# Conditioning products with the conditions stationary on column quarters, full-precision queries for the first half, and key scores by pairs of heads

## The chip, the core and the metric

One Trainium2 chip, one NeuronCore. The core has TensorE (PE in the profile: matrix products into PSUM, its weight loads shown apart as PEld), VectorE (DVE), ScalarE (ACT), GpSimd (POOL) and SyncE (SP, which here only issues transfers), and 16 DMA engines. The metric is the device time of one launch in microseconds (us).

## The reference, cut to what matters

512 prompt tokens and 8 sample tokens of 1024 numbers pass one layer. `D_MODEL` is 1024, all in float32.

```python
mod = jax.nn.silu(c) @ lp['w_mod'] + lp['b_mod']          # c: 9 conditions, w_mod: 1024 x 6144
sh1, sc1, gt1, sh2, sc2, gt2 = jnp.split(mod, 6, axis=-1)
hn = modulate(rmsnorm(x, lp['g_norm1']), sh1, sc1)        # rows * (1 + sc) + sh
z = hn @ lp['w_in']                                       # xr, gr, q, k, v, gate_r, gate_a
# causal convolution, gated linear recurrence, windowed attention, gated merge -> merged
x1 = x + gt1[:, None, :] * (merged @ lp['w_out'])
h2 = modulate(rmsnorm(x1, lp['g_norm2']), sh2, sc2)
q = (hf @ w_pq).reshape(n, PEER_HEADS, 2, PEER_DHALF)     # hf: the rows of h2; w_pq: 1024 x 2048
s = jnp.einsum('nhsd,hskd->nhsk', q, sub_keys)            # 8 heads x 2 sides x 128 keys
sv, si = lax.top_k(s, PEER_TOPK)                          # 16 of 128 on each side, then 16 of 256 sums
# 128 experts a token: out = sum_e g_e * gelu(h2 . u_tab[e]) * v_tab[e]
x2 = x1 + gt2[:, None, :] * peer(h2, ...)
```

## The kernel before, in words

Rows are kept transposed (features on the 128 partitions, tokens along the free axis). The tokens go in two chunks: chunk 0 has 256 prompt tokens, chunk 1 the other 256 and the 8 samples. Each chunk passes the dense layer; then come the experts of each tile of 128 tokens.

**Weights.** A piece is 128 x 1024 numbers (512 KB), one output block of 128 features. SP loads the pieces in a fixed order into a ring of 8 slots (5 once the experts have begun). Piece number n waits for the product that last read its slot (`PIECE_AFTER`), and SP works its list strictly in order (`load`, `load_until`, `load_while`).

**Products.** `_plan` writes down all 391 products in the order in which TensorE makes them. Each takes one of 6 PSUM banks in turn (`take`), and waits until the bank's last reader has released it. DVE and ACT follow the same list. In chunk 0 most dense products are *split* (`project_split`, L790 to L792): the piece and the rows are each divided into a rounded high part and a rest, and three passes of 128 x 256 replace one in full precision. ACT makes the high part of a piece (L1115) when it reads a certain earlier product (`ROUND_AT`), and POOL makes the rest (L1978); ACT waits for the piece to land before it goes on. Rows are split by ACT (L1139) and DVE (L1480). In chunk 1, and where only full precision is used, `project` (L777) makes 8 matmuls from one piece. A float32 matmul stands in the trace as two records, so a split product has 24 records and a full one 16.

**Conditioning.** `mod` needs 48 pieces of `w_mod`. `modulation(i)` (L800) takes two pieces as the stationary operand, 8 blocks each, and moves the 9 conditions past each block: 16 matmuls of 128 x 9, 32 records. Eight such products stand at the start (four before the first norm, four behind it), five among the `xr` products (the convolution's input), two behind `v`, one ahead of the attention scores, and one in each of the 8 attention steps. DVE adds the bias (L1450).

**From the second norm to the experts, chunk 0.** TensorE sums squares (L806), turns the residual rows `x1` and the rows `h2` into token rows (L928, 16 matmuls of which half are `rowsh`), then makes the 8 query products `pq` 0 to 7, all split, then the key scores of heads 0 to 3 (L941), tile by tile, two heads to a product. The first key product is copied to `stage[0]` (L1319); DVE finds the 16 best keys of head 0 from it (from L1837), and then the first list of expert numbers is ready.

**The experts.** From product `PEER_FROM` on every engine goes in 270 *quarters*. In a quarter POOL issues 2 gathers of `u_tab` rows (128 rows of 4 KB, 512 KB) and some of `v_tab` (L1942), DVE makes the dot products (L1817), ACT the weights, and TensorE adds the `v` rows into `y` (two matmuls of 128 x 512 each, L1082, 4 records). The dense products that are left (the second half of chunk 0's queries, and all of chunk 1) are dealt out over the first 140 quarters by their costs in `COST` (`_limits`): those up to `HALF_WAY` over 120 quarters, the rest over 20. A gather into a row slot waits for the dot product or the sum that last read it, and POOL does its part of the split products in the same queue, between the gathers.

## Time and profile before

| | us |
|---|---|
| median of 3 runs | 2311.34 (2298.8 to 2312.43) |
| profiled execution, its own time | 2307.78 |
| its span | 2306.0 |
| first expert gather issued | 545.3 |
| last expert gather issued | 2282.9 |

The span is what the trace covers, from the first instruction to the last; the profiled execution's own time is 1.8 us longer. A "busy" share says how much of the stretch an engine worked, not that it was the one waited for. Gathers stand on POOL as short issues of about 1 us; the time of their transfers is in the DMA share.

### The profile page before, as it was taken

The page shows a single profiled execution, that of the slowest core. Times are in us where ns is not written, and L with a number is a line of the kernel's source. Part 1 is how long each engine was busy: PE and PEld are TensorE (multiplying, and loading weights), DVE is VectorE, ACT ScalarE, POOL GpSimd, SP SyncE. Part 2 cuts the span into 40 slices and gives each one's busy share as a digit, 9 for nine tenths or more (in the row PEclk, how much of TensorE's full clock was granted, in tenths as well). Part 3 has the DMA queues.
Part 4 walks back from the last instruction along what each step waited for, and adds up shares of the span by engine and source line. Part 5 has one row for each costly group of instructions (what it writes and reads, how often), then busy time and mean ns, then how long its engine had stood idle before and what let it go on. Part 6 is the DMA issues. An engine that isn't in the chain of part 4 may idle for free. (4 is left out here: it accounts for less than half of the span.)

```text
span 2306.0 us, 24412 instructions
## 1 busy us (share of the span) xinstructions
PE 1929.8 (84%) x7430; PEld 1234.3 (54%) x7430; DVE 1286.9 (56%) x3103; ACT 719.3 (31%) x1940; POOL 1328.0 (58%) x1126
## 2 busy tenths in 40 slices
PE   8796899986688768899988698888888888888888
PEld 8795889976555545677756453333333333333333
DVE  1526430525598888776768655555555554555531
ACT  1344452343234445312223333222232222222222
POOL 0323123744445445554755577777777777777773
PEclk8688789998799989989999899999999999999999
DMA  6443434536787868899999999999999999999996
GB/s 224 145 165 110 155 135 158 183 124 215 274 300 296 308 244 287 321 366 340 377 372 344 348 365 397 402 384 392 378 388 407 408 367 377 372 403 399 374 377 249
DMA packets 203026, 705.05 MB, mean 306 GB/s; under 512 B 22633, under 2 KB 32177, under 8 KB 202609
## 3 DMA queue, kind: packets, MB, share of 16 engines
q0 software_dynamic: 149760, 545.33, 62.1%
q1 hardware_dynamic: 53136, 158.16, 19.4%
q8 instruction: 61, 1.00, 0.2%
q14 instruction: 69, 0.56, 0.1%
HBM read 692.84 MB, written 12.64 MB: 306 GB/s over the span
## 5 line engine op out<-in xcount | busy, mean ns | idle before, releaser
L1082 PE MATMUL y<-arena 128*128 128x512 f32 x2080 | 989.5, 613 | 198.2 <-DMA arena<-in_v_tab,pku 139.8
L1817 DVE CUSTOM_DVE_ANT_0 arena<-arena 128x1024 f32<-128x1024 f32 x520 | 629.6, 1232 | 458.3 <-DMA arena<-in_u_tab,pku 439.1
L1942 POOL DMA_INDIRECT arena<-in_u_tab,pku x520 | 574.8, 1105 | 423.2 <-DVE pk L1817 230.2
L1082 PEld LDWEIGHTS y<-arena 128*128 128x128 f32 x2080 | 379.5, 193 | 751.9 <-issue 644.8
L1942 POOL DMA_INDIRECT arena<-in_v_tab,pku x520 | 556.3, 1070 | 165.1 <-issue 120.1
L1978 POOL TENSOR_TENSOR w_lo<-arena,w_hi 128x1024 fp32r<-128x1024 f32 x80 | 193.9, 2428 | 367.3 <-ACT w_hi L1115 367.3
L777 PE MATMUL acc<-arena 128*128 128x264 f32 (+1 forms) x1568 | 367.8, 390 | 5.7 <-DMA arena<-w_xr 5.7
L777 PEld LDWEIGHTS acc<-arena 128*128 128x128 f32 x1568 | 302.0, 193 | 87.3 <-issue 32.7
L790 PE MATMUL acc<-h_hi,w_hi 128*128 128x256 f32 x496 | 157.4, 317 | 30.8 <-POOL w_lo L1978 16.0
L1373 ACT ACTIVATE arena<-const,pk 128x128 f32<-128x128 f32 x520 | 164.9, 388 | 16.3 <-PE acc L777 16.3
L1115 ACT CAST w_hi<-arena 128x1024 fp32r<-128x1024 f32 x80 | 83.6, 1047 | 267.5 <-PE acc L792 92.7
L791 PE MATMUL acc<-h_lo,w_hi 128*128 128x256 f32 x496 | 150.4, 303 | 0.0
L792 PE MATMUL acc<-h_hi,w_lo 128*128 128x256 f32 x496 | 150.0, 302 | 0.0
L790 PEld LDWEIGHTS acc<-h_hi,w_hi 128*128 128x128 f32 x496 | 105.8, 213 | 33.0 <-POOL w_lo L1978 17.1
L800 PEld LDWEIGHTS acc<-small,arena 128*128 128x128 f32 x768 | 117.1, 244 | 10.9 <-issue 10.8
L800 PE MATMUL acc<-small,arena 128*128 128x9 f32 x768 | 116.2, 295 | 7.0 <-DMA arena<-w_mod 7.0
L1361 ACT ACT_TABLE_LOAD x35 | 44.9, 1283 | 239.2 <-issue 200.1
L1361 ACT ACTIVATE pk<-pk 128x8 f32<-128x8 f32 x65 | 13.5, 208 | 299.7 <-issue 288.7
L791 PEld LDWEIGHTS acc<-h_lo,w_hi 128*128 128x128 f32 x496 | 105.6, 213 | 0.6
L792 PEld LDWEIGHTS acc<-h_hi,w_lo 128*128 128x128 f32 x496 | 105.3, 212 | 0.0
L1364 ACT ACTIVATE pk<-pk 128x1 f32<-128x1 f32 x520 | 103.6, 281 | 2.1
L1837 DVE MAX8 pk<-arena 128x8 f32<-128x128 f32 x132 | 38.8, 294 | 114.1 <-DMA arena<-key_rows 78.1
(225 smaller groups left out, 1683.3 us busy)
## 6 DMA issues: line engine op xcount, KB each, us to landing
arena<-w_mod SPq DMA_DIRECT2D x48, 512.0 KB, 4.0
arena<-w_pq SPq DMA_DIRECT2D x32, 512.0 KB, 6.2
arena<-w_xr SPq DMA_DIRECT2D x20, 512.0 KB, 4.6
arena<-w_qk SPq DMA_DIRECT2D x20, 512.0 KB, 4.1
arena<-w_gr SPq DMA_DIRECT2D x20, 512.0 KB, 5.3
arena<-w_rnn SPq DMA_DIRECT2D x16, 640.0 KB, 5.4
arena<-in_u_tab,pku POOLq DMA_INDIRECT x520, 6.7
arena<-in_v_tab,pku POOLq DMA_INDIRECT x520, 6.6
```

The source lines that it names most:

```text
L777: mm = pe.matmul(a[:, 0:n], w[:, k, :], rhs[:, k, 0:n], start=(k == 0), stop=(k == ks - 1))
L790: pe.matmul(a[:, 0:n], w1[:, k, :], hi[k][:, 0:n], start=(k == 0), stop=False)
L791: pe.matmul(a[:, 0:n], w1[:, k, :], lo[k][:, 0:n], start=False, stop=False)
L792: mm = pe.matmul(a[:, 0:n], w2[:, k, :], hi[k][:, 0:n], start=False, stop=(k == DC - 1))
L800: mm = pe.matmul(a[:, c * NCOND:(c + 1) * NCOND], ws[c][:, k, :], cond[:, k, :], start=(k == 0), stop=(k == DC - 1))
L1082: mm = pe.matmul(y[:, h, :], diag[:, s % NDIAG, :], vt_row[j][:, h * 512:(h + 1) * 512], start=first, stop=True, skip_group_check=True)
L1115: act.copy(w_hi[HI_SLOT[piece]], src[:, 0:D]).then_inc(s_hi, 1)
L1364: ins = act.activation(wcol[g % NWEIGHTS][:, j:j + 1], gl[:, j:j + 1], ACT.Copy, scale=gains[:, j:j + 1])
L1373: act.activation(diag[:, s % NDIAG, :], ident if g < GROUPS else cst("selT"), ACT.Copy, scale=wcol[g % NWEIGHTS][:, j:j + 1]).then_inc(s_d ...
L1817: dve.tensor_tensor_reduce(u_row[j], u_row[j], hcur[tile % 2], 1.0, 0.0, ALU.mult, ALU.add, dots[g % 2][:, j:j + 1]).then_inc(s_urd, 1)
L1942: pool.indirect_dma_start(out=row, out_offset=None, in_=table, in_offset=bass.IndirectOffsetOnAxis(ap=idx, axis=0), **more).then_inc(signa ...
L1978: pool.tensor_tensor(lo, ring[PIECE_SLOT[p]][:, 0:D], hi.bitcast(F32), ALU.subtract).then_inc(s_lo, 1)
```

## The change

Three things. **First**, a conditioning product now takes four pieces. The conditions, padded from 9 to 32 columns with zeros (`cond`, a new place in the arena, cleared by DVE), are the stationary operand, and the four pieces move past them in blocks of 128 columns: for each of the 8 blocks of features four matmuls, one for each quarter of TensorE's columns, writing 32 partitions of PSUM each. That is 32 matmuls of 32 x 128 for four pieces. The result lies with conditions on the partitions; ACT copies it to `mrow`, and a later product `modT` transposes it back, from which DVE adds the bias. There are 12 such products and 12 transposes, at the places that the table `MODS` gives. **Second**, the queries of chunk 0 are made in full precision, straight from `h2T` and the piece as it lands; the split of `h2` and of 16 pieces goes. **Third**, the key scores are made after every 4 query products, for two heads, with key pieces half as large; `rowsh` stands behind the first of them. `PEER_FROM` moves accordingly: the experts begin after 4 query products of chunk 0 instead of 8, and in chunk 1 `HALF_WAY` is now the first key product, after 4 query products. Small moves go with it: SP loads the parameters (`par`) behind the first rows instead of behind two pieces, and DVE makes the gains of the second norm behind chunk 0's `rnn` products. ACT now reads the conditioning products, so the rounding of pieces (`ROUND_AT`) may hang on them too: `gr` 1 to 3 are rounded when ACT reads conditioning product 8, ahead of the first scores.

```diff
-SPLIT = ("xr", "gr", "qk", "v", "gate_r", "gate_a", "attn", "out", "pq")
-PIECE_COLS = {"band": 6 * P, "rnn": RC * P}
+SPLIT = ("xr", "gr", "qk", "v", "gate_r", "gate_a", "attn", "out")
+PIECE_COLS = {"band": 6 * P, "rnn": RC * P, "keys": 4 * P}
...
+NMODS = 6 * DC // 4
+MODS = {"first": [("mod", 0), ("mod", 1)], "second": [("mod", 2), ("mod", 3)] + [("modT", i) for i in range(4)],
+        ("xr", 2): [("mod", 4)], ("xr", 4): [("modT", 4)], ("xr", 6): [("mod", 5)], ("xr", 8): [("modT", 5)],
+        ("v", CT - 1): [("mod", 6)], ("band", RC - 1): [("modT", 6), ("mod", 7)], ("turn", QK_THEN[-2]): [("modT", 7)],
+        "scores": [("mod", 8)], ("o", 0): [("modT", 8), ("mod", 9)], ("o", 1): [("modT", 9)],
+        "norm": [("mod", 10), ("mod", 11)], "rows": [("modT", 10), ("modT", 11)]}
...
-        for name in ("rowsx", "rowsh"):
-            for i in range(2 * (CT + ch)):
-                product(ch, name, i, (), 1.0)
-        for q in range(2):
-            for c in range(PH * q, PH * q + PH):
+        mods(ch, "norm")
+        for i in range(2 * (CT + ch)):
+            product(ch, "rowsx", i, (), 1.0)
+        mods(ch, "rows")
+        for pair in range(PH // 2):
+            for c in range(4 * pair, 4 * pair + 4):
                 split(ch, "pq", c)
-            for i in range(2 * (CT + ch)):
-                product(ch, "keys", 2 * (CT + ch) * q + i, (("keys", q),), 0.9)
-            if q == 0:
+            for t in range(CT + ch):
+                product(ch, "keys", (CT + ch) * pair + t, (("keys", pair),), 0.9)
+            for i in range(0 if pair else 2 * (CT + ch)):
+                product(ch, "rowsh", i, (), 1.0)
+            if pair == 1:
...
-KEYS_B = 2 * (CT + 1)
-HALF_WAY = NO[1, "keys", KEYS_B - 1] + 1
+HALF_WAY = NO[1, "keys", 0] + 1
...
             def project_split(ch, name, c, hi, lo, whole):
-                if ch:
+                p = (ch, name, c)
+                if p not in SPLIT_NO:
                     project(ch, name, c, whole)
                     return
...
-            def modulation(i):
-                ws = [await_piece(pe, (0, "mod", 2 * i + c))[:, 0:D].rearrange("p (k m) -> p k m", k=DC) for c in range(2)]
-                a = take(0, "mod", i)
-                for c in range(2):
-                    for k in range(DC):
-                        mm = pe.matmul(a[:, c * NCOND:(c + 1) * NCOND], ws[c][:, k, :], cond[:, k, :], start=(k == 0), stop=(k == DC - 1))
-                mm.then_inc(s_ready, 1)
+            def modulations(ch, place):
+                for what, i in MODS.get(place, ()) if ch == 0 else ():
+                    yield NO[0, what, i]
+                    if what == "mod":
+                        ws = [await_piece(pe, (0, "mod", 4 * i + q))[:, 0:D].rearrange("p (k m) -> p k m", k=DC) for q in range(4)]
+                        a = take(0, "mod", i)
+                        for k in range(DC):
+                            for q in range(4):
+                                mm = pe.matmul(a[32 * q:32 * q + 32, 0:P], cond[:, k, :], ws[q][:, k, :], start=(k == 0), stop=(k == DC - 1))
+                    else:
+                        a = take(0, "modT", i)
+                        await_read(pe, 0, "mod", i)
+                        mm = pe.transpose(a[:, 0:P], mrow[i], ident)
+                    mm.then_inc(s_ready, 1)
...
-                yield NO[ch, "rowsh", 0]
+                yield from modulations(ch, "rows")
+                yield NO[ch, "pq", 0]
                 pe.wait_ge(s_h, ch * 2 * DC + 2 * DC)
-                yield from token_rows(ch, "rowsh", h2T)
...
-                        if c == 0 and ch == 0:
-                            pe.wait_ge(s_norm, 2 * DC)
-                        project_split(ch, "pq", c, h1_hi, h1_lo, h2T)
+                        project(ch, "pq", c, h2T)
```

On TensorE at the start of the program stood before (L800 is `modulation`, L806 the sum of squares, L790 to L792 the first `xr` product):

```order
L800 MATMUL acc<-small,arena 128x9 x64
L806 MATMUL acc<-arena,const 128x256 x8
L800 MATMUL acc<-small,arena 128x9 x64
L790 MATMUL acc<-h_hi,w_hi 128x256
L791 MATMUL acc<-h_lo,w_hi 128x256
L792 MATMUL acc<-h_hi,w_lo 128x256
```

and stands now (L808 is the new conditioning matmul, L812 its transpose, L793 to L795 the first `xr` product):

```order
L808 MATMUL acc<-arena 32x128 x64
L818 MATMUL acc<-arena,const 128x256 x8
L808 MATMUL acc<-arena 32x128 x64
L812 MATMUL acc<-const,arena 128x128 x4
L793 MATMUL acc<-h_hi,w_hi 128x256
L794 MATMUL acc<-h_lo,w_hi 128x256
L795 MATMUL acc<-h_hi,w_lo 128x256
```

128 matmuls of 128 x 9 became 128 of 32 x 128 for 16 pieces, and four transposes follow.

On SP, around the end of chunk 0's residual, the transfers stood before in this order (L578 loads pieces, L648 the rows of chunk 1):

```order
L578 DMA arena<-w_out 128x1024 x6
L643 DMA arena<-in_xT 128x8x256
L578 DMA arena<-w_out 128x1024 x2
L578 DMA arena<-w_pq 128x1024 x8
L648 DMA arena<-in_xT 128x8x264
L652 DMA const<-in_const 128x264 x2
L598 DMA x_rows<-arena 128x512 x4
L578 DMA arena<-w_keys 128x1024
L578 DMA arena<-w_pq 128x1024 x2
```

and stand now (L585 loads pieces, L653 the rows of chunk 1):

```order
L585 DMA arena<-w_out 128x1024 x6
L648 DMA arena<-in_xT 128x8x256
L585 DMA arena<-w_out 128x1024 x2
L585 DMA arena<-w_mod 128x1024 x8
L653 DMA arena<-in_xT 128x8x264
L657 DMA const<-in_const 128x264 x2
L585 DMA arena<-w_pq 128x1024 x4
L585 DMA arena<-w_keys 128x512
L585 DMA arena<-w_pq 128x1024 x2
L605 DMA x_rows<-arena 128x512 x4
L585 DMA arena<-w_pq 128x1024 x2
```

The last 8 pieces of `w_mod` now stand ahead of the query pieces, and the first query pieces come behind the rows of chunk 1.

On TensorE, from the second norm of chunk 0 on, stood before (L806 the sum of squares, L928 both kinds of token rows, L790 to L792 the split queries, L941 the key scores):

```order
L806 MATMUL acc<-arena,const 128x256 x8
L928 MATMUL acc<-const,arena 128x128 x32
L790 MATMUL acc<-h_hi,w_hi 128x256
L791 MATMUL acc<-h_lo,w_hi 128x256
L792 MATMUL acc<-h_hi,w_lo 128x256
...
L941 MATMUL acc<-arena 128x128 x16
L806 MATMUL acc<-arena,const 128x264 x8
```

and stands now (L818 the sum of squares, L808 and L812 the conditioning, L940 token rows, L780 full-precision queries, L954 key scores):

```order
L818 MATMUL acc<-arena,const 128x256 x8
L808 MATMUL acc<-arena 32x128 x64
L940 MATMUL acc<-const,arena 128x128 x16
L812 MATMUL acc<-const,arena 128x128 x2
L780 MATMUL acc<-arena 128x256 x32
L954 MATMUL acc<-arena 128x128 x8
L940 MATMUL acc<-const,arena 128x128 x16
L780 MATMUL acc<-arena 128x256 x32
L954 MATMUL acc<-arena 128x128 x8
L818 MATMUL acc<-arena,const 128x264 x8
```

Between the token rows and the first key scores stand 32 matmuls in full precision where 192 split ones stood, and two conditioning products came in ahead of the token rows.

## Rows read from the trace of the kernel before

**Rows 1.** Page: busy time of TensorE, then the span in 40 slices.

```profile
PE 1929.8 (84%) x7430; PEld 1234.3 (54%) x7430; DVE 1286.9 (56%) x3103; ACT 719.3 (31%) x1940; POOL 1328.0 (58%) x1126
PE   8796899986688768899988698888888888888888
DMA  6443434536787868899999999999999999999996
```

**Rows 2.** Source view, the expert gathers on POOL: ns min/median/max, first and last start.

```profile
L1942 POOL DMA_INDIRECT arena<-in_u_tab,pku x520: 933/940/1992, 545.3 to 2246.4; - x174
L1942 POOL DMA_INDIRECT arena<-in_v_tab,pku x520: 932/937/1996, 594.5 to 2282.9; - x174
```

**Rows 3.** Windows: stretch, its length, busy us of each engine, clock, DMA share, GB/s.

```profile
4.00:24.00 20.00, 16.97 (x80) 17.00 (x80) 5.18 (x31) 4.05 (x10) 0.00 (x0) 1.00 1.01 372
7.00:74.16 67.16, 55.26 (x272) 54.22 (x272) 16.07 (x63) 12.65 (x24) 9.31 (x4) 0.78 0.55 196
74.16:148.50 74.34, 74.34 (x513) 74.34 (x513) 29.61 (x46) 19.99 (x40) 19.52 (x8) 0.78 0.48 161
148.50:239.00 90.50, 69.58 (x398) 63.10 (x399) 47.81 (x86) 44.10 (x79) 30.53 (x13) 0.84 0.36 121
239.00:352.00 113.00, 101.27 (x656) 93.28 (x655) 47.15 (x147) 54.68 (x118) 26.46 (x11) 0.83 0.44 150
406.60:452.50 45.90, 45.90 (x386) 45.71 (x384) 27.94 (x37) 18.01 (x23) 35.37 (x15) 1.00 0.55 188
487.00:545.30 58.30, 36.45 (x258) 35.37 (x256) 19.47 (x62) 22.28 (x46) 14.25 (x7) 0.81 0.23 79
545.30:1100.00 554.70, 455.80 (x1862) 333.84 (x1863) 430.28 (x1090) 197.30 (x545) 277.49 (x245) 0.90 0.83 305
1405.00:2306.00 901.00, 744.12 (x1595) 283.45 (x1593) 448.71 (x1029) 232.72 (x753) 678.99 (x635) 0.99 0.98 379
```

**Rows 4.** Timeline, PE: start us, us, engine, line, operation, tiles, count, [idle before].

```profile
7.03 27.45 PE L800 MATMUL acc<-small,arena 128*128 128x9 f32 x128 [7.03 <-DMA arena<-w_mod]
74.16 0.58 PE L790 MATMUL acc<-h_hi,w_hi 128*128 128x256 f32 x1 [11.87 <-DVE h_lo L1480]
82.20 3.63 PE L800 MATMUL acc<-small,arena 128*128 128x9 f32 x32
...
86.40 0.41 PE L791 MATMUL acc<-h_lo,w_hi 128*128 128x256 f32 x1
91.20 0.28 PE L790 MATMUL acc<-h_hi,w_hi 128*128 128x256 f32 x1
```

**Rows 5.** Timeline, PE: full-precision product of ten pieces (chunk 0).

```profile
352.37 4.48 PE L777 MATMUL acc<-arena 128*128 128x256 f32 x20
356.49 0.47 PE L790 MATMUL acc<-h_hi,w_hi 128*128 128x256 f32 x1
```

**Rows 6.** Timeline, PE: products on one half of the columns (chunk 1).

```profile
1022.88 1.88 PE L1082 MATMUL y<-arena 128*128 128x512 f32 x4
1024.69 4.20 PE L916 MATMUL acc<-arena 128*64 128x2 f32 x66
```

**Rows 7.** Waits in 233:348 us, the attention steps: total us, times, longest.

```profile
ACT w_hi L1115 <- DMA arena<-w_gr: 24.0, 4, 7.5
```

**Rows 8.** Timeline, PE: first query product of chunk 0.

```profile
501.85 0.39 PE L790 MATMUL acc<-h_hi,w_hi 128*128 128x256 f32 x1 [2.87 <-DVE h_lo L1480]
```

**Rows 9.** Timeline, DVE: first search for the best keys.

```profile
534.34 0.30 DVE L1837 MAX8 pk<-arena 128x8 f32<-128x128 f32 x1 [32.55 <-ACT arena L1319]
```

**Rows 10.** DMA issues: KB each, median us from issue to landing.

```profile
arena<-w_mod SPq DMA_DIRECT2D x48, 512.0 KB, 4.0
arena<-in_xT SPq DMA_DIRECT2D x2, 1056.0 KB, 13.2
```

**Rows 11.** Waits in 545:1100 us: total us, times, longest.

```profile
POOL arena L1942 <- DVE pk L1817: 167.0, 31, 22.2
PEld acc L790 <- POOL w_lo L1978: 17.1, 5, 7.6
```

More of the change, by code:

```diff
@@ L140, in chunk @@
             product(ch, "turn", last, (), 0.45)
+            mods(ch, ("turn", last))
             last = c
-        if first:
-            mods(15)
         product(ch, "turn", last, (), 0.45)
+        mods(ch, "scores")
         product(ch, "s", 0, (), 0.9)
@@ L321 @@
 A_END = A_HOT + 2 * TOPK * TOPK
+A_COND = A_Y
 A_GATES = A_P + 1536
@@ L672, in dense @@
                                         rows_of(t))
-                        if ch and q == 0:
+                        if ch and pair == 0:
+                            for i in range(2 * CT):
+                                t, h = divmod(i, 2)
+                                yield from load_while(NO[ch, "rowsh", i])
+                                yield NO[ch, "rowsh", i]
+                                store_spill(ch, "rowsh", i, h_rows[tile_of(ch, t), :, h * 512:(h + 1) * 512])
+                        if ch and pair == 1:
                             for h in range(2):
@@ L1062, in dense @@
             def dense():
-                pe.wait_ge(s_cond, 1)
-                for i in range(8):
-                    yield NO[0, "mod", i]
-                    modulation(i)
-                    if i == 3:
-                        yield NO[0, "norm", 0]
-                        first_norm(0)
+                pe.wait_ge(s_cond, 2)
+                yield from modulations(0, "first")
+                yield NO[0, "norm", 0]
+                first_norm(0)
+                yield from modulations(0, "second")
                 for ch in range(2):
@@ L1122, in take, with modulations @@
                 return a
+            def modulations(ch, place):
+                for what, i in MODS.get(place, ()) if ch == 0 else ():
+                    if what == "mod":
+                        yield NO[0, "mod", i]
+                        a = take(0, "mod", i)
+                        release(act.copy(mrow[i], a[:, 0:P]), 0, "mod", i)
             def first_norm_squares(ch):
@@ L1257, in chunk @@
                         roots(ch, 1)
+                    yield from modulations(ch, ("turn", last))
+                    last = c
+                yield from modulations(ch, "scores")
                 yield NO[ch, "s", 1]
@@ L1293, in chunk @@
                 root(ch, 1)
+                yield from modulations(ch, "norm")
                 for i in range(2 * (CT + ch)):
@@ L1770, in chunk @@
                 modulate(ch, 3 * DC, h2T, h2T)
+                yield from modulations(ch, "rows")
                 if ch == 0:
[L1772 to L1774 removed]
                     yield NO[1, "norm", 0]
```

237 lines of the change are left out of this document (109 added, 128 removed).

## The prediction

> **What bounds the kernel now.** I read the page first: the slices show TensorE at about 0.8 to 0.9 throughout, while the DMA engines fill only from the tenth slice on [rows 1]. The source view of the gathers gives the seam: the first expert gather goes out at 545.3 us, the last at 2282.9 us [rows 2]. So there are two programs in a row. From 0 to 545 us TensorE is what is waited for: DMA share 0.36 to 0.55, TensorE busy 81 to 100% between 7 and 500 us, except in the stretch from 487 us, where 36.45 of 58.30 us are busy [rows 3]. From 545 us the experts set the pace: DMA share 0.83 up to 1100 us and 0.98 from 1405 us [rows 3]. Whatever brings the first gather forward moves the end by as much, if the gather phase keeps its 1761 us. Nearly all of the change lies ahead of the seam. The sum is made against the profiled execution, 2307.8 us; the median of the runs lies 3.6 us above it.
>
> **The price of a conditioning product.** Before, a product of two pieces has 32 records and takes 3.63 us at 2.4 GHz, one record every 0.11 us [rows 4]; at the start 128 records take 27.45 us, 0.21 us each, which is the spacing of 1.2 GHz, though the clock column still has 1.00 there [rows 3, 4]. The new product of four pieces is 32 matmuls of 128 moving columns, 64 records. A record of 256 moving columns in full precision takes 4.12 / 20 = 0.206 us [rows 5], so one of 128 takes about 0.105 us. One after another, 64 of them are 6.8 us, exactly what four pieces cost before: without overlap between the column quarters nothing is won on this term. With all four at once it would be 1.7 us. No row shows a product on quarters; the nearest are those on one half of the columns, always the same half for 64 in a row, 66 records in 4.20 us [rows 6], and they tell nothing of overlap. I choose between the ends by the order of issue: the two records of a float32 matmul go to the same quarter and follow one another, so that the second record of one matmul can run beside the first of the next, but no further. That gives 32 x 0.105 = 3.4 us; with its start I take **3.6 us**, and keep 1.7 and 6.8 for the range.
>
> Here a rule speaks against the change. The rows show weight loads and products both busy 45.7 and 45.9 of 45.9 us, all rows of the array in use [rows 3]: loads hide behind products. The Trainium skill (TensorE: Matmul & The Clock Gate, "Part 3: Packing small matmuls") says that loads overlap with running matmuls only where the row group differs; by it the quarters, which all use the same rows, could not hide their loads, and a product would cost more than 6.8 us. The trace disagrees for full-width products; the same section reports three column tiles at 2.38 times, which would make the product 2.9 us, an estimate.
>
> A second term could be the change of tile shape. The half-column products start at 1024.69 us, while the matmuls ahead of them end at 1022.88 + 1.88 = 1024.76 us [rows 6]: no gap, so I take nothing. The Trainium skill (TensorEngine Tiling (Array Packing), "Key Properties") says that changing the tiling mode drains the engine; the row shows no such stop.
>
> **The clock.** After a conditioning product the split matmuls last 0.41 us instead of 0.28 (86.40 against 91.20 us): the engine had made 128 x 9 products for 3.6 us, and fell to 1.2 GHz for 3 to 4 us [rows 4]. Over the `xr` stretch the granted clock is 0.78 [rows 3]. With 128 moving columns I expect most of this to go, and leave 2 us in the sum for what stays.
>
> **Start, to the first split product: 74.16 to 56 us, -18.** Four pieces (2.1 MB) must land before product 0; at 372 GB/s [rows 3] that is near 10 us. At 1.2 GHz products 0 and 1 take 7 us each; the second waits for pieces 4 to 7 behind the rows and constants, 5.9 MB in all, to about 21 us, and ends at 28. The norm takes 5.6, products 2 and 3 at a mixed clock 9, transposes 1: 44 us. Then the chain of gains, modulation and splitting, now 11.87 us of idle TensorE [rows 4], stays: 56.
>
> **xr and v: 74.34 to 47.5 us, -27.** Ten `xr` and two `v` products at 45.9 / 16 = 2.87 us [rows 3] are 34.4; three conditioning products 10.8; two transposes 0.3; 2 for the clock. Before, the same stretch held seven units. DVE's convolution and POOL's rests keep up: DVE is busy 29.61 and POOL 19.52 of 74.34 us [rows 3].
>
> **Bands to the first scores: +2.** 90.50 us with 20.9 us of idle TensorE [rows 3], a chain through ACT and DVE. Product 7 lies in that idle time. ACT now waits for four `qk` pieces one by one, each 4.0 us from issue to landing [rows 10], where they came three at a time: +2.
>
> **Attention steps: -14.** Eight units at 3.5 us go from the steps (28 us), and one product comes in. If only TensorE held the steps, that is -25; if only the chain mask, exponential, normalise did, 0. ACT already waits 24.0 us in this stretch for `gr` pieces [rows 7]. Now it waits about 4 us for a piece in most steps and some 5.5 us for `gr` 1 to 3 ahead of the first exponential. 113 / 8 is 14.1 us a step; I take half the gain.
>
> **Second norm to the first list: -18.** First query product at 501.85 us, first key search at 534.34 [rows 8, 9]: 32.5 us, of which eight split products are 23. Products 10 and 11 (7.2 us) fill the wait for `h2`. The query pieces are asked for only behind product 10, at 491 us, behind the 1056 KB of rows that take 13.2 us from about 484 us [rows 10]: queries start near 499. Four full products at 3.3 us [rows 5] and 1.5 us of low clock, then 2.6 us for copy and scores without castings ahead of them: search at 516.3. If the pieces were there, -21; if they come late, -12.
>
> **Gather phase: +7.** Four more pieces lie in it: 2.1 MB at 379 GB/s [rows 3] are 5.5 us. TensorE's work up to half way: 12 full products for 8 split ones and four `rowsh`, +18 us, less four queries and most key products of chunk 1, put off to the last 20 quarters. POOL's part of eight pieces goes, and with it waits of 17.1 us [rows 11]. Bounds: -15, if these waits held the pace, and +35, if TensorE (455.8 of 554.7 us busy [rows 3]) does. POOL's 167.0 us behind the dot products [rows 11] say that the gathers wait on a chain, which stays. I take 1.5 us beside the pieces.
>
> Sum: -18 - 27 + 2 - 14 - 18 + 7 = -68; 2307.8 - 68 = 2240, and 2242 as a median.
>
> **Rivals.** (1) *All four quarters at once*, chance 0.15: products at 1.7 us, -7 at the start, -5 in `xr`, -2 at the norm: 2228. (2) *The quarters one after another, clock up*, 0.15: +14 at the start (half clock), +10 in `xr`, +8 in bands and steps, +5 at the norm: 2279. (3) *The gather phase gives back*, 0.09: its upper bound, +28 on the forecast: 2270; DMA share 0.98 late on speaks for it, 0.83 early against. (4) *Slower than before*, 0.06: one after another, and quarters that leave three quarters of the array idle hold the clock at 1.2 GHz as the 9-column products do. A product is then 64 x 0.21 = 13.7 us. Start 83 us (+9), `xr` +9, bands with products 7 and 8 +18, steps -9, norm 0, gather +7: +34, so 2344. It decides from about 10 us a product. For it: the clock after 128 x 9 products; against: 128 moving columns are the shape of the transposes, not 9. Forecast, 0.55: 2225 to 2262.
>
> **How the numbers follow.** The range takes in (1) with the lower bound of the gather phase, 2205, and (2) to a little above, 2285. About 1% (23 us) is what a measurement can tell from no change. Under 2288 lie the forecast, (1) and most of (2) and (3): 0.85. Within 1%: 0.09, from the upper ends of (2) and (3). Slower: 0.06, (4).
>
> **What would show it.** Length of one 32-column product (3.6; 1.7; 6.8; 13.7 us); first split product at 56 us; granted clock from there to the bands near 0.95; ACT's wait for `gr` pieces above 24 us; first key search near 459 us and first gather near 470; from there to the last gather 1745 us. It is wrong if the first gather is earlier than 455 or later than 500, or if that length is off by more than 20.

## The result, and the profile after

| | before | changed |
|---|---|---|
| median of 10 runs | 2301.81 us (2287.44 to 2312.43) | 2202.63 us (2195.07 to 2207.29) |
| profiled execution, its span | 2306.0 us | 2195.4 us |
| first expert gather | 545.3 us | 473.8 us |
| last expert gather | 2282.9 us | 2172.3 us |

The ratio is 0.9567, 95% interval 0.9542 to 0.9592: 4.3% faster, where 3% was forecast (2242 against 2311.3). The measured time lies 2.4 us under the range. The kernel before came out at 2301.8 us over ten runs, 9.5 us below the median of three that the sum started from, so in microseconds the gain is 99 in the medians and 110.6 between the two profiled spans, against 69 forecast.

The page of the changed kernel, in the lines of [rows 1]; the gathers as in [rows 2]:

```profile
PE 1827.5 (83%) x7314; PEld 1124.6 (51%) x7314; DVE 1280.7 (58%) x3084; ACT 704.7 (32%) x1930; POOL 1288.9 (59%) x1110
PE   3875799879898587999987998888878888788888
DMA  7544234579998787989999999999999999999996
```

```profile
L1960 POOL DMA_INDIRECT arena<-in_u_tab,pku x520: 937/941/1992, 473.8 to 2135.8; - x174
L1960 POOL DMA_INDIRECT arena<-in_v_tab,pku x520: 937/941/1992, 501.2 to 2172.3; - x174
```

TensorE works 102 us less, and the DMA engines fill one to two slices earlier. The first gather is 71.5 us earlier, and the stretch from there to the last gather is 1698.5 us instead of 1737.6: 39.1 us more are won behind the seam, where the forecast had a loss of 7. The timeline of TensorE up to the first split product (columns as in [rows 4]) shows the new conditioning product, and one between split products later on:

```profile
10.10 3.19 PE L808 MATMUL acc<-arena 128*32 128x128 f32 x64 [10.10 <-DMA arena<-w_mod]
20.02 3.35 PE L808 MATMUL acc<-arena 128*32 128x128 f32 x64 [6.72 <-DMA arena<-w_mod]
26.95 1.95 PE L808 MATMUL acc<-arena 128*32 128x128 f32 x64
33.34 3.51 PE L808 MATMUL acc<-arena 128*32 128x128 f32 x64 [4.44 <-DMA arena<-w_mod]
46.42 0.71 PE L812 MATMUL acc<-const,arena 128*128 128x128 f32 x2 [9.57 <-ACT arena L1138]
59.27 0.58 PE L793 MATMUL acc<-h_hi,w_hi 128*128 128x256 f32 x1 [9.99 <-DVE h_lo L1509]
...
70.02 1.95 PE L808 MATMUL acc<-arena 128*32 128x128 f32 x64
71.90 0.38 PE L793 MATMUL acc<-h_hi,w_hi 128*128 128x256 f32 x1
```

Four pieces take 1.95 us at full clock and about 3.4 us at half, where two pieces took 3.63. There is no gap where the column tiling changes (70.02 + 1.95 = 71.97, and the next product starts at 71.90); as the ends of matmuls are modelled, a stop of about 0.1 us could still hide there.

The windows of the changed kernel, cut at the same events as those of the prediction (columns as in [rows 3]): start, `xr` and `v`, attention steps, second norm to the first gather, then quarters 0 to 30, 30 to 140, and the rest:

```profile
7.00:59.27 52.27, 16.96 (x277) 14.64 (x277) 15.63 (x59) 13.31 (x28) 9.29 (x4) 0.72 0.69 252
59.27:109.08 49.81, 45.30 (x482) 44.02 (x482) 30.92 (x42) 20.00 (x42) 19.65 (x8) 0.89 0.56 190
200.90:301.87 100.97, 69.76 (x471) 59.87 (x468) 51.79 (x137) 58.22 (x123) 33.48 (x13) 0.85 0.34 120
436.80:473.80 37.00, 31.72 (x273) 27.72 (x273) 16.91 (x56) 9.69 (x22) 0.02 (x1) 0.95 0.61 205
473.80:629.60 155.80, 131.66 (x538) 98.65 (x537) 125.87 (x328) 51.82 (x148) 88.90 (x78) 0.92 0.96 357
629.60:1304.40 674.80, 587.51 (x2268) 407.32 (x2267) 502.06 (x1286) 234.75 (x673) 372.38 (x329) 0.93 0.91 336
1304.40:2172.30 867.90, 730.19 (x1570) 278.85 (x1568) 440.38 (x1020) 225.13 (x738) 668.66 (x633) 1.00 1.01 390
```

The kernel before, in windows of the same view over its first 30 quarters and its quarters 30 to 140:

```profile
545.30:745.60 200.30, 153.80 (x659) 117.42 (x660) 150.60 (x359) 68.18 (x174) 103.47 (x85) 0.87 0.82 298
745.60:1405.50 659.90, 566.71 (x2168) 389.43 (x2168) 488.43 (x1256) 217.77 (x639) 366.48 (x328) 0.93 0.90 336
```

The surprise is in the first 30 quarters: 200.3 us before, 155.8 now. POOL is busy 14.6 us less in them. The next 110 quarters give 15 us back, and they move 336 GB/s x 674.8 us = 226.7 MB where they moved 221.7. SP issues 84 pieces of weights in them instead of 74, so ten pieces (some of them smaller than 512 KB) are loaded later than before, and 5 MB at 336 GB/s are 15 us.

### The profile page after: what moved, and what is told of

It is laid out like the page before. It is cut to its first block, busy times and chain, and to the rows that moved or that the text cites. A ratio compares the mean times of both kernels' runs of the same rounds, so it can differ in the third digit from the quotient of the medians.

```text
span 2195.4 us, 24146 instructions
## 1 busy us (share of the span) xinstructions
PE 1827.5 (83%) x7314; PEld 1124.6 (51%) x7314; DVE 1280.7 (58%) x3084; ACT 704.7 (32%) x1930; POOL 1288.9 (59%) x1110
## 4 chain that ended last, share of the span: by engine, by line
DMA 22%; PE 19%; issue 8%; POOL 4%; DVE 3%; ACT 1%; POOLq 0%; SPq 0%; ACTq 0%; DVEq 0%
DMA arena<-in_v_tab,pku 19%; PE y L1090 13%; PE acc L780 5%; POOL arena L1960 4%; DMA arena<-key_rows 1%; DVE arena L1835 1%; DMA arena<-in_u_tab,pku 1%; PE acc L954 1%; PE acc L928 0%; DMA h_rows<-arena 0%; DVE pku L1856 0%; DMA key_rows<-arena 0%; DVE pk L1855 0%; ACT pk L1389 0%; DVE pku L1868 0%
## 5 line engine op out<-in xcount | busy, mean ns | idle before, releaser
L780 PE MATMUL acc<-arena 128*128 128x264 f32 (+1 forms) x1824 | 424.8, 389 | 12.8 <-DVE arena L1502 8.5
L780 PEld LDWEIGHTS acc<-arena 128*128 128x128 f32 x1824 | 350.1, 193 | 103.1 <-issue 37.0
L1996 POOL TENSOR_TENSOR w_lo<-arena,w_hi 128x1024 fp32r<-128x1024 f32 x64 | 156.6, 2453 | 266.0 <-ACT w_hi L1123 266.0
L793 PE MATMUL acc<-h_hi,w_hi 128*128 128x256 f32 x368 | 115.4, 314 | 12.2 <-DVE h_lo L1509 10.0
L794 PE MATMUL acc<-h_lo,w_hi 128*128 128x256 f32 x368 | 109.2, 297 | 0.0
L795 PE MATMUL acc<-h_hi,w_lo 128*128 128x256 f32 x368 | 109.0, 296 | 0.0
L793 PEld LDWEIGHTS acc<-h_hi,w_hi 128*128 128x128 f32 x368 | 76.2, 207 | 14.4 <-DVE h_lo L1509 10.3
L794 PEld LDWEIGHTS acc<-h_lo,w_hi 128*128 128x128 f32 x368 | 75.9, 206 | 0.9 <-issue 0.2
L795 PEld LDWEIGHTS acc<-h_hi,w_lo 128*128 128x128 f32 x368 | 75.7, 206 | 0.0
L834 PE MATMUL acc<-arena 128*128 128x256 f32 (+1 forms) x208 | 54.7, 420 | 15.4 <-DVE arena L1570 13.0
```

The lines of the kernel that those rows point to most:

```text
L780: mm = pe.matmul(a[:, 0:n], w[:, k, :], rhs[:, k, 0:n], start=(k == 0), stop=(k == ks - 1))
L793: pe.matmul(a[:, 0:n], w1[:, k, :], hi[k][:, 0:n], start=(k == 0), stop=False)
L794: pe.matmul(a[:, 0:n], w1[:, k, :], lo[k][:, 0:n], start=False, stop=False)
L795: mm = pe.matmul(a[:, 0:n], w2[:, k, :], hi[k][:, 0:n], start=False, stop=(k == DC - 1))
L1996: pool.tensor_tensor(lo, ring[PIECE_SLOT[p]][:, 0:D], hi.bitcast(F32), ALU.subtract).then_inc(s_lo, 1)
```

## The experiments

Two theories stood against each other on the gather phase. **A**: the kernel before loses about 22 us in a pause behind a late transfer of key scores, and the waits for rounded rests make up the remainder. **B**: the split queries among the first quarters hold POOL's queue. A third, **C**, was that the gather phase keeps its own pace whatever the queries do. On the conditioning product the question was what makes 64 records take 1.95 us.

### The change taken apart: `queries` and `queries_pairs`

```diff
-SPLIT = ("xr", ..., "out", "pq")
+SPLIT = ("xr", ..., "out")
...
-                        project_split(ch, "pq", c, h1_hi, h1_lo, h2T)
+                        project(ch, "pq", c, h2T)
```

This run also lets the late pieces of chunk 0 use the fifth ring slot, as the changed kernel does; before, they had four.

> The kernel before with one part of the change: chunk 0's queries in full precision (with the five ring slots that this frees early), conditioning and key order as before. First gather: 545.3 us before; here the wait for the rests of h2 (2.9 us) goes and 8 products cost 3.3 instead of 2.87 us, so within 2 us of 545. Theory A (of the 45 us that the changed kernel gains in its first 30 quarters, about half is the 22 us pause behind the late loading of the best-key scores of head 2, the rest the waits for the rounded rests on POOL): the first 30 quarters take about 180 us instead of 200, the whole -15 to -22 us against before. Theory B (all of it is the split queries' work on ACT and POOL): 156 us, the whole -40 to -45. Theory C (the gather phase has its own pace and the gain comes from elsewhere): within 5 us of before.

Measured: 2279.82 us against 2301.57 in the same comparison, ratio 0.9884 (0.983 to 0.9937). The first gather goes out at 539.4 us, 6 us earlier, not within 2 of 545. The first 30 quarters:

```profile
539.40:711.10 171.70, 148.45 (x587) 110.65 (x588) 132.24 (x343) 63.52 (x168) 87.99 (x79) 0.91 0.91 343
```

That is -28.6 us, between A and B, and C falls. Quarters 30 to 140 gave 20.6 back (680.5 against 659.9 us).

The second run adds the order of the third part of the change (key scores after four queries, `rowsh` behind the first, half-way point at the first key product of chunk 1), and leaves conditioning as it was:

> The kernel before with full-precision queries and key scores by pairs of heads, that is the changed kernel without its conditioning. First gather near 528 us: four queries of 3.3 us, half of the key scores and eight blocks of transposes leave the stretch ahead of it. Theories A and B: first 30 quarters about 156 us as in the changed kernel, so -17 from the first gather and -45 behind it, about -60 us against before; the conditioning then accounts for the other 40 to 50 us of the changed kernel, all ahead of the first gather. Theory C: -17 only.

Measured: 2254.98 us, ratio 0.9786 (0.9735 to 0.9837), -47 us in the medians. First gather at 524.0 us; first 30 quarters:

```profile
524.00:681.70 157.70, 131.73 (x538) 98.61 (x537) 126.16 (x328) 51.88 (x148) 85.98 (x79) 0.92 0.95 354
```

157.7 us is the changed kernel's 155.8 within the scatter. So by medians, and taken in this order, the three parts are worth 22 us (queries), 25 us (pairs) and some 50 us (conditioning), and the conditioning's part lies ahead of the seam: 524.0 - 473.8 = 50.2 us, with 1697.7 and 1698.5 us from first to last gather in the two kernels.

### Which split products cost the gather phase: `second_full`

Of the queries only 8 to 15 are made in one pass of full precision, the first eight stay split:

```diff
-                if p[0] in SPLIT and ch == 0:
+                if p[0] in SPLIT and ch == 0 and not (p[0] == "pq" and p[1] >= PH):
...
```

> The kernel before; of chunk 0's queries only 8 to 15, which lie among the first quarters of the experts, are made in full precision, so that ACT casts and POOL subtracts none of these 8 pieces; ring, key order and everything ahead of the first gather as before. It reads the rounded h2 for them, so its part of those queries lacks the rests of h2; the matmuls are as many and as long as with the whole h2. Theory B (in the kernel before the gathers of the first quarters stand in POOL's queue behind the rests, and these behind ACT's castings, 29 us in all): the first 10 quarters take 44 us instead of 60, the first 30 about 172 instead of 200, as in the kernel with all queries in full precision, and quarters 0 to 140 together 5 to 10 us less, since the later ones give most of it back. Rival (the five ring slots did it, which this kernel doesn't have): 60 and 200 us as before.

Measured: 2278.64 us, ratio 0.9909 (0.988 to 0.9938), as good as `queries`. The first 30 quarters:

```profile
539.00:710.60 171.60, 146.79 (x587) 110.01 (x588) 132.25 (x343) 63.48 (x168) 90.17 (x80) 0.92 0.92 343
```

171.6 us as forecast, so the split of these eight pieces costs the kernel before 29 us there, and the fifth ring slot, which this run lacks, is not needed for the gain. Quarters 30 to 140 gave 16 us back (675.9 against 659.9), so up to quarter 140 the gain is 12.7 us, where 5 to 10 were expected. POOL's timeline of the kernel before shows one way in which the split costs time (columns as in [rows 4]): the gathers are issued 1.25 us apart, until a rest stands in the queue, which waits for ACT's casting:

```profile
551.65 0.94 POOL L1942 DMA_INDIRECT arena<-in_u_tab,pku  x1 [0.31 <-issue]
555.92 2.41 POOL L1978 TENSOR_TENSOR w_lo<-arena,w_hi 128x1024 fp32r<-128x1024 f32 x1 [3.33 <-ACT w_hi L1115]
558.76 2.46 POOL L1978 TENSOR_TENSOR w_lo<-arena,w_hi 128x1024 fp32r<-128x1024 f32 x1 [0.43 <-ACT w_hi L1115]
561.37 0.97 POOL L1942 DMA_INDIRECT arena<-in_u_tab,pku  x1
...
581.24 1.21 POOL L1942 DMA_INDIRECT arena<-in_u_tab,pku  x1 [0.30 <-issue]
589.30 3.01 POOL L1978 TENSOR_TENSOR w_lo<-arena,w_hi 128x1024 fp32r<-128x1024 f32 x1 [6.84 <-ACT w_hi L1115]
592.46 1.76 POOL L1942 DMA_INDIRECT arena<-in_u_tab,pku  x1
```

From 551.65 to 561.37 and from 581.24 to 592.46 us no gather is issued. Six such rests take 16.2 us, and POOL waits 13.0 us for their castings. The sum, 29 us, has the size of the gain, but that is a coincidence: all six lie in the first ten quarters, and only half of the gain does. In windows of quarters 0 to 10 and 10 to 30, the kernel before and then `second_full`:

```profile
545.30:605.40 60.10, 41.59 (x256) 38.88 (x256) 45.45 (x82) 17.67 (x36) 40.78 (x30) 0.79 0.72 249
605.40:745.60 140.20, 112.21 (x403) 78.53 (x404) 105.15 (x278) 50.51 (x138) 62.70 (x56) 0.91 0.86 319
```

```profile
539.00:585.30 46.30, 40.53 (x196) 34.68 (x196) 33.88 (x80) 14.10 (x41) 27.57 (x24) 0.96 0.95 351
585.30:710.50 125.20, 106.16 (x391) 75.33 (x392) 98.28 (x263) 49.38 (x127) 62.53 (x56) 0.90 0.90 340
```

The first ten quarters gain 13.8 us. The twenty behind them gain 15.0 us although no rest stands in them, and there it is A's pause that went: POOL's longest wait behind the dot products (DVE's, L1817 and L1824) was 22.21 us and is now 7.80.

```profile
637.48 1.14 POOL L1942 DMA_INDIRECT arena<-in_u_tab,pku  x1 [22.21 <-DVE pk L1817]
```

```profile
609.10 1.14 POOL L1949 DMA_INDIRECT arena<-in_u_tab,pku  x1 [7.80 <-DVE pk L1824]
```

SP issues the load of head 2's scores 37.7 us after the first gather (576.68 us) where it was 64.7 us before (609.98), and DVE no longer waits for it. So **the split of the late queries is the cause of the 29 us, as B says, but POOL's queue accounts for about half; the other half is the pause that A named**, which follows from the same split. By what chain the rests delayed that load no run separates.

The first gather came 6 us earlier here too, though nothing ahead of it was meant to change. ACT's timeline before tells why: the castings of the *second* eight pieces stood ahead of its copies of the first eight queries, and one of them waited for its piece:

```profile
520.77 0.37 ACT L1313 COPY arena<-acc 128x256 f32<-128x256 f32 x1 [2.48 <-PE acc L792]
527.40 1.04 ACT L1115 CAST w_hi<-arena 128x1024 fp32r<-128x1024 f32 x1 [6.25 <-DMA arena<-w_pq]
```

The key products wait for all eight copies; in both experiments this wait is gone.

### The pause behind the key scores: `stage_first`

```diff
+                if k == 9:
+                    load_stage(2)
                 if k < len(LIMITS):
                     course.until(LIMITS[k])
-                if k % 8 == 1 and k // 8 + 1 <= HEADS:
+                if k % 8 == 1 and k // 8 + 1 <= HEADS and k != 9:
                     load_stage(k // 8 + 1)
```

> The kernel before, with one transfer moved: in quarter 9 SP issues the load of head 2's key scores ahead of the pieces and stores that it issued first, and does nothing else differently. Theory A: the 18.9 us wait of DVE for that load (22.2 us on POOL) goes or shrinks to under 8 us, and the kernel gets 10 to 20 us faster. Rival, the pause was not lost time, since the transfers are behind anyway: the wait goes, the time stays within 5 us. Second rival: the load waits as long, since it is the crowd of transfers and not the queue's order that makes it late: no change in either.

Measured: 2298.73 us, ratio 0.9956 (0.9921 to 0.9992), 10 us by the ratio and 3 by the medians. DVE's wait for the scores fell from 18.9 to 4.2 us, but POOL's pause only from 22.2 to 15.0: its longest wait is then put down to a product of TensorE.

```profile
633.86 1.14 POOL L1944 DMA_INDIRECT arena<-in_u_tab,pku  x1 [15.00 <-PE acc L779]
```

The first 30 quarters took 192.6 us, 7.7 less. DVE's shorter wait shows that the place in SP's queue made the transfer late, so the second rival falls. But this edit prices a part of the pause only: the load now goes out 57.9 us after the first gather (605.84 against 547.97 us) instead of 64.7, while in `second_full` it went out after 37.7.

### The half-way point: `half_way`, `half_way_again`

```diff
-HALF_WAY = NO[1, "keys", 0] + 1
+HALF_WAY = NO[1, "keys", 2 * (CT + 1) - 1] + 1
```

> The changed kernel with one number undone: the point of the dense work that must be reached by quarter 120 is behind the last key product of the second pair of heads of chunk 1 (8 queries), as before, and not behind the first key product (4 queries). Theory A (the other 19 us that the gather phase gains with the pairs come from this: less dense work in the first 120 quarters): quarters 0 to 120 get 15 to 25 us longer (690 now), the last 20 quarters 5 to 8 us shorter, the whole 8 to 18 us slower than the changed kernel. Rival (they come from the pairs themselves: half as large stores, key scores in time for the searches): 0 to 120 within 5 us of 690 and the whole within 4 us.

Measured: 2209.26 us, ratio 0.9602 (0.9544 to 0.9661). Quarters 0 to 120 took 716.4 us instead of 690.2, the next 20 took 125.3 instead of 140.4: the expected signs, 11 us in the sum. But the whole is only 6.6 us slower than the changed kernel, between A's 8 and the rival's 4, and the interval of the ratio holds the changed kernel's. So it ran again beside the changed kernel:

> The changed kernel with the half-way point behind eight queries of chunk 1 instead of four, a second time. In the first profiles the first 140 quarters took 841.7 against 830.6 us. Theory A (the point is worth 11 us): 8 to 14 us slower than the changed kernel in the medians. Rival (the difference of 11 us is the scatter of two profiles): within 4 us.

> The changed kernel, to stand beside the two variants on the same chip. All theories: 0.957 of the kernel before, near 2203 us.

Measured: 2214.87 us (0.962, 0.958 to 0.966) against 2195.31 us (0.9534, 0.95 to 0.9568) for the changed kernel, with intervals that do not meet: 19.6 us, more than A's 8 to 14, and the rival falls. The point is worth 7 to 20 us, so it may be most of the 25 us of the part with the pairs. The profiles also give the scatter of the gather phase: the same changed kernel took 1698.5 and 1708.7 us from first to last gather, the half-way variant 1709.1 and 1728.7. A difference of 10 us in one profile's gather phase says nothing by itself; the first 30 quarters (155.8 and 158.0 us) and the first gather (473.8 and 473.5 us) of these two profiles agree within 3 us.

### What overlaps in a conditioning product: `one_quarter`, `two_quarters`

```diff
-                        for k in range(DC):
-                            for q in range(4):
+                        for q in range(4):
+                            for k in range(DC):
                                 mm = pe.matmul(a[32 * q:32 * q + 32, 0:P], ...)
```

> The changed kernel, with the same 32 matmuls of a conditioning product in another order: all 8 blocks of one column quarter, then the next quarter. A product that finds its pieces takes 1.95 us in the changed kernel (64 records, 0.031 us each). Theory A (matmuls on different quarters run beside one another, four at a time, if they are next to one another in the order): here they run one after another, 64 x 0.105 = 6.8 us. Rival (the narrow stationary operand or the 128 moving columns make each matmul cheap, whatever its quarter): 1.95 us again. Time of the whole by theory A: products at the start, in xr and ahead of the queries are on the path, 8 of them by 4.9 us, so 25 to 40 us slower than the changed kernel; by the rival the same.

> The changed kernel, with the matmuls of a conditioning product alternating between two column quarters, first quarters 0 and 1 over the 8 blocks, then 2 and 3. Theory A (as many at a time as different quarters stand next to one another): 3.4 to 3.6 us a product. Theory of the prediction (a matmul's two records follow one another on the same quarter, so that only two matmuls overlap however many quarters there are), which the changed kernel's 1.95 us already speaks against: it would give the same 1.95 us here. Rival (cheap matmuls whatever the order): 1.95 us as well, and then the run with one quarter at a time tells the two apart.

Two back to back products with one quarter at a time, and one with two in turn (timelines, columns as in [rows 4]):

```profile
29.41 11.31 PE L808 MATMUL acc<-arena 128*32 128x128 f32 x128
```

```profile
28.92 3.29 PE L808 MATMUL acc<-arena 128*32 128x128 f32 x64
```

A product takes 11.31 / 2 = 5.65 us, 3.29 us and, with four quarters in turn, 1.95 us. Only the order of the same 32 matmuls differs, so they run beside one another across column quarters: 1.7 times with two, 2.9 times with four. The same length of time out of the middle of a product, with one, two and four quarters in turn, shows the pace (columns as in [rows 3]):

```profile
29.55:30.64 1.09, 1.09 (x12) 1.09 (x11) 0.00 (x0) 0.00 (x0) 0.00 (x0) 1.00 0.94 357
```

```profile
29.05:30.14 1.09, 1.09 (x22) 1.09 (x22) 0.00 (x0) 0.00 (x0) 0.00 (x0) 1.00 1.05 402
```

```profile
27.08:28.17 1.09, 1.09 (x44) 1.09 (x44) 0.00 (x0) 0.00 (x0) 0.00 (x0) 1.00 0.90 263
```

12, 22 and 44 records touch these 1.09 us; 2, 2 and 4 of them had begun earlier, so 10, 20 and 40 begin in them. On one quarter a record takes its turn every 0.11 us, about what a full-width record of 128 columns takes (16 of the key products in 463.12 - 461.26 = 1.86 us, 0.116 each), and four quarters go at four times that pace. A whole product gains less than four times because its last records still run out, and because 64 records one after another would be 7.0 us, not 5.65: even with one quarter at a time the last records of one and the first of the next run beside one another, here from 30.75 to 31.1 us. That excludes cheap matmuls, and the prediction's overlap of two only.

The whole took 2215.0 us with one quarter at a time, 2201.8 with two, one run each. The first gather went out at 489.9 us instead of 473.8, so one at a time costs 16 us there and 12 in the whole, under the 25 to 40 expected. A product costs 3.7 us more, not the 4.9 of the forecast; that other waits cover the rest was not tested.

Here the two rules of the prediction can be weighed. Weight loads and matmuls of different quarters overlap although all use the same rows: 44 loads beside 44 matmuls in the 1.09 us above. The Trainium skill (TensorE: Matmul & The Clock Gate, "Part 3: Packing small matmuls") lets loads overlap only where the row group differs; the trace disagrees for column quarters. Its 2.38 times for three column tiles lies between the 1.7 and 2.9 measured here. And no run shows, above about 0.1 us, the stop that the Trainium skill (TensorEngine Tiling (Array Packing), "Key Properties") gives for a change of the tiling mode.

### What holds the start: `root_early`, `root_early2`

ACT's timeline of the changed kernel:

```profile
17.14 0.21 ACT L1360 ACTIVATE pk<-pk 128x10 f32<-128x10 f32 x1
35.04 1.04 ACT L1123 CAST w_hi<-arena 128x1024 fp32r<-128x1024 f32 x1 [17.69 <-DMA arena<-w_xr]
...
45.16 1.04 ACT L1123 CAST w_hi<-arena 128x1024 fp32r<-128x1024 f32 x1 [6.59 <-DMA arena<-w_xr]
46.11 0.43 ACT L1138 COPY arena<-acc 128x128 f32<-128x128 f32 x2
46.55 1.28 ACT L1149 ACT_TABLE_LOAD   x1
47.85 0.47 ACT L1149 ACTIVATE arena<-acc,par 128x256 f32<-128x256 f32 x1
```

Since ACT reads the conditioning products, it comes to its first reading early, and ahead of a reading it casts what is due: four `xr` pieces, the last of which lands at 45 us. The norm's sum, ready at 27 us, waits until 47.85. The first variant lets these castings come only behind the readings:

```diff
+    at[3] = NO[0, "xr", 0]
...
-                round_pieces(NO[ch, name, i])
+                if NO[ch, name, i] >= NO[0, "xr", 0]:
+                    round_pieces(NO[ch, name, i])
```

> The changed kernel, with ACT reading the first four conditioning products and the norm as they come, and rounding the first three xr pieces behind them and the fourth at the first xr product; in the changed kernel ACT waits from 17 to 45 us for these pieces before it reads anything, and the first split product starts at 59.3 us. Theory A (that order holds the start): root at about 28 us instead of 47.9, first split product at 44 to 46 us, everything behind it moved by as much, -13 to -15 us in the whole. Rival (the start is held by the transfers of the pieces, of which the fourth xr piece lands at 45 us, and by POOL's rests of 2.4 us each): the first product comes early but the tenth does not, under -5 us.

Measured: 2184.18 us, ratio 0.9473 (0.9424 to 0.9523). The root ran at 28.3 us, the first split product came at 49.2, not at 44 to 46, and the first gather at 459.8, 14.0 us earlier. What kept it from 45 stands in DVE's timeline, beside POOL's:

```profile
37.73 8.76 DVE L1504 TENSOR_SCALAR arena<-arena,mod 128x256 f32<-128x256 f32 x8
```

```profile
37.68 7.04 POOL L1998 TENSOR_TENSOR w_lo<-arena,w_hi 128x1024 fp32r<-128x1024 f32 x3 [37.23 <-ACT w_hi L1124]
```

The second variant casts one piece at conditioning product 2, and two behind the rows:

```diff
+    at[0:4] = [NO[0, "mod", 2]] + 2 * [NO[0, "modT", 3]] + [NO[0, "xr", 0]]
...
-                    round_pieces(-1)
                     round_rows(ch, 0, xT, h_hi)
+                    round_pieces(NO[0, "modT", 3])
```

> The changed kernel with ACT's castings of the first xr pieces ordered anew: the first piece when ACT reads conditioning product 2, the second and third behind the castings of the rows, the fourth at the first xr product. In the earlier version that rounds three pieces right behind conditioning product 3, POOL made its three rests of 2.35 us from 37.7 to 44.7 us, and DVE's eight modulations took 8.76 us beside them instead of 2.67. Theory A (DVE stands still for as long as POOL's rests run, each modulation slipping in between two of them): here one rest at most lies beside them, they take 2.7 to 5 us, and the first split product starts at 44 to 46 instead of 49.2 us; the second and third are there 2.5 us apart, so the gain at the tenth xr product is about 3 us, and the whole 2184 less 3. Rival (the modulations wait for the castings' reads, not for POOL): 8 to 9 us again and the same start.

Measured: the eight modulations take 2.67 us again, the first split product starts at 43.9 us, the first gather goes out at 455.1 us (at 459.6 in the profile of the second time, below).

```profile
37.08 1.36 DVE L1493 SCALAR_TENSOR_TENSOR mod<-mod,par 128x72 f32<-128x72 f32 x1
38.48 2.67 DVE L1503 TENSOR_SCALAR arena<-arena,mod 128x256 f32<-128x256 f32 x8
```

```profile
36.02 2.33 POOL L1997 TENSOR_TENSOR w_lo<-arena,w_hi 128x1024 fp32r<-128x1024 f32 x1 [35.57 <-ACT w_hi L1124]
```

Even here the small operation in front, 0.23 us long in the changed kernel, takes 1.36 and ends at 38.44, when POOL's rest has just ended (38.35). Theory A of this experiment holds for the start. The whole came to 2187.34 us, ratio 0.951 (0.9451 to 0.9569), no better than the first variant, although its first gather was 4.7 us earlier. Once more beside the changed kernel:

> The changed kernel with ACT's first castings behind its reads, a second time. The first gather went out at 455.1 us instead of 473.8. Theory A (all of it reaches the end): 18 us faster than the changed kernel, near 2185. Rival (the gather phase gives part back): under 12 us faster.

Measured: 2186.09 us (0.9502, 0.9464 to 0.954) against 2195.31 us. That is 9 us, as the rival has it (under 12), and 15 against the changed kernel's ten earlier runs. The ratios' intervals overlap a little. All fourteen runs of the two variants lie between 2174.5 and 2194.5 us, of the changed kernel's sixteen three do. So it is faster than both kernels by all that was measured, by 9 to 15 us; that all 14 to 19 us of the earlier gather reach the end is not shown.

## Why the prediction was wrong, by its own steps

- **Start, -18**: -14.9 (59.27 us). The products were 1.95 or 3.4 us, not 3.6 and 7, and should have given more. The step missed that ACT's readings now stood behind its castings. It took over the chain of 11.87 us of idle TensorE unchanged, and did not follow ACT's order to the root. `root_early2` shows what the shorter products allow: 43.9 us.
- **`xr` and `v`, -27**: from 74.34 to 49.8 us, -24.5. Shorter products were made up for by 4.5 us of idle TensorE and by the clock: 0.89, where near 0.95 was expected. It was at half not behind a conditioning product, as before, but behind pauses: for 4.6 us after the 10 us of idle TensorE ahead of the first split product, and again from 94.9 to 101.3 us, after TensorE had waited 3.89 us for DVE to free a bank. DVE was late there because POOL made four rests: the forecast that the two keep up did not hold (columns as in [rows 4]).

```profile
84.81 6.67 DVE L1516 SCALAR_TENSOR_TENSOR arena<-arena,par 128x256 f32<-128x256 f32 x3 [3.80 <-ACT arena L1251]
93.86 1.52 DVE L1516 SCALAR_TENSOR_TENSOR arena<-arena,par 128x256 f32<-128x256 f32 x3
```

```profile
83.72 9.97 POOL L1996 TENSOR_TENSOR w_lo<-arena,w_hi 128x1024 fp32r<-128x1024 f32 x4 [6.48 <-ACT w_hi L1123]
```

Three operations of DVE took 6.67 us while the rests ran, and three of the same form 1.52 us when they had ended at 93.69.
- **Bands to first scores, +2**: from 90.5 to 91.8 us, +1.3.
- **Attention steps, -14**: from 113.4 to 101.0 us, -12.4. The reason given was wrong: ACT waited 14.5 us for `gr` pieces, less than the 24.0 of [rows 7], not more.
- **Second norm to the first list, -18**: from 50.7 to 29.6 us, -21.1. The 6 us that `queries` and `second_full` win are in it; the wait of 6.25 us for a piece of the *next* eight queries was in the trace and was not read.
- These five make -71.5 us against -75. So far the sum was right, in part by luck: the products were shorter than forecast, and ACT's order at the start took that gain away. The length of the product was wrong: 3.6 us was chosen, 1.95 is near the end of the bound that rival (1) took, to which I gave 0.15. The overlap was argued from the order of the two records, with no row that shows it, and the runs refuted it.
- **Gather phase, +7, bounds -15 and +35**: -39.1 in the profiles, and it is this step that failed. The first-to-last gather of 1745 us was to be wrong if it was off by more than 20; it was off by 46. The gain was taken as the 17.1 us that *TensorE* waited for rests [rows 11]. But POOL issues the gathers, and its queue held the rests themselves (16.2 us) and their waits for ACT (13.0 us). The same [rows 11] were read as "the gathers wait on a chain, which stays". It did not stay: `second_full` shows that 29 us of the first 30 quarters went with eight pieces, 13.8 in the ten quarters where the rests stood, and 15.0 behind them, where the longest wait of that chain, 22.2 us, fell to 7.8. The half-way point was mentioned as a shift of work only, and given no price; `half_way` puts 7 to 20 us on it. Against this stands what the forecast had right, that pieces are moved and not removed: quarters 30 to 140 gave 15 us back.
- Two readings were off without deciding anything. TensorE is busy 69.58 of 90.50 us, 77%, in the bands [rows 3], not 81% or more, and in the stretch from 487 us the DMA share is 0.23, not 0.36. And 2307.8 - 68 with 3.6 us for the median is 2243, not 2242.
- What stays open: in the medians the gain is 99 us, in the profiles 110.6. The gather phase of one kernel scatters by 10 us and more, so of the 39.1 perhaps 10 are scatter; from quarter 140 on, where the kernels do the same, it is 877.4 us before and 867.9 and 871.9 in two profiles of the changed kernel. How the part of the pairs divides between the half-way point and earlier key scores was not separated further.

## What to carry to other kernels

When work leaves an engine, do not price it only by who waits for its result: look at what stands behind it in the same queue, above all where that queue also issues the transfers that set the pace. And when a sum of waits equals a gain, look whether both lie in the same stretch: here 29 us of rests and waits stood in ten quarters that gained 13.8. When an engine gets a new early reading to do, follow everything that hangs on its readings (here the castings). And where the price of an operation has no row in the trace and the bounds are a factor of four apart, keep the end in the range with a chance that fits; an argument on the order of issue is not evidence.

## What the runs showed of the hardware

- Matmuls of 32 stationary columns on different quarters of the array run beside one another when they alternate: 5.65, 3.29 and 1.95 us for 64 records with one, two and four quarters in turn, each record still 0.27 us long in the trace. Inside a product four quarters reach four times the pace of one (44 records against 12 in 1.09 us).
- DVE's operations on SBUF nearly stood still while POOL subtracted: eight `TENSOR_SCALAR` of 256 took 8.76 us beside three rests (the longest 2.45 us, as long as a rest), and 2.67 without. In `root_early2` it was POOL that lost: two rests took 5.78 us, where one alone takes 2.33, while DVE's eight `TENSOR_TENSOR` from 41.07 us kept their 2.77. By the Trainium skill (SBUF — State Buffer, "Who interferes with whom") VectorE in a two-port mode and GpSimd lock each other out of a shared port for a whole instruction. The trace agrees on the lock; that the `TENSOR_SCALAR` ran in a two-port mode it does not show, since they took hardly less time than the `TENSOR_TENSOR` (2.67 against 2.77 us).
- With four quarters in turn and 128 moving columns the engine's clock did not fall behind a conditioning product: the split matmuls that follow it at 71.90 us last 0.28 us from the second on, where they lasted 0.41 us behind the 9-column products [rows 4].
